# A mixer layer on eight cores: the opening reordered, gains spread by matmuls, matmuls on zeros while x comes in

### What does this kernel compute?

```python
def _rmsnorm(x, g):
    r = rsqrt(mean(x * x, axis=-1) + EPS)
    return x * r * g

proj = einsum('bsd,de->bse', _rmsnorm(x, norm_g), w_in)     # 1024 -> 3072
b_g, c_g, u, z_a, v, z_b = split(proj)                      # 512 columns each
cu = c_g * u
y_a = b_g * conv3(cu) * silu(z_a)
# four channel groups, trailing windows 2, 4, 8, 16, minus the token itself
pooled = einsum(window_mean(v) - v, pool_w)                 # a 128x128 map per group
y_b = pooled * pool_scale * silu(z_b)
y = _rmsnorm(x + concat(y_a, y_b) @ w_out, final_g)
```

### What was edited?

The gains come as one row each instead of 128 equal rows; matmuls with a column of ones spread them over the partitions, and copies take them from PSUM. The x tiles go first; each of GpSimd's first roots is followed by a weight piece; zb comes as two pieces. The small constants and states wait for the first half of zb. Tiles 4 and 5 wait for piece 7 (u, c, za, b of j = 1), tiles 6 and 7 for piece 8; before it was piece 4 (zb) and piece 5 (j = 0). The first four tiles are normalised, transposed and copied in halves, through four banks. S's v chunks follow all of block 0's. TensorE multiplies zeros between the first transposes.

```diff
-W_PIECES = [[(COL_V + 128 * g, 128)] for g in GS_DOWN] + [[(COL_ZB, 512)]] + [
+W_PIECES = [[(COL_V + 128 * g, 128)] for g in GS_DOWN] + [[(COL_ZB + 256, 256)], [(COL_ZB, 256)]] + [
     [(COL_U + 128 * j, 128), (COL_C + 128 * j, 128), (COL_ZA + 128 * j, 128), (COL_B + 128 * j, 128)]
     for j in range(4)]
...
+            def spread_gains(i):
+                pe.wait_ge(m_g, 32)
+                pe.wait_ge(p_id.sem, p_id.n("ones"))
+                t.matmul(pP[i][:, :], lhsT=ones[:, :], rhs=xt[4 + i // 2][0:1, (i % 2) * 512:(i % 2 + 1) * 512], start=True,
+                         stop=True).then_inc(pe_g.up(i), 1)
+
+            def keep_busy(n):
+
+                pe.wait_ge(d_init.sem, d_init.n("zeros"))
+                for _ in range(n):
+                    t.matmul(pP[3][:, :], lhsT=hT[1][:, 1, 0:128], rhs=hT[1][:, 0, :], start=True, stop=True)
+
+            def first_transposes(gs):
...
+                for h in range(2):
+                    pe.wait_ge(d_xs.sem, d_xs.n((gs, h)))
+                    for kc in range(4 * h, 4 * h + 4):
+                        ins = t.transpose(out=first_bank(gs, h)[:, kc - 4 * h, :], in_=xsb[gs % 2][:, kc * 128:(kc + 1) * 128],
+                                          identity=ident_bf[:, :])
+                    ins.then_inc(pe_tr.up((gs, h)), 1)
...
-            for gs in range(4):
-                transposes(gs, gs % 2, alt=(gs % 2 == 1))
+            keep_busy(6)
+            spread_gains(0)
+            spread_gains(1)
+            keep_busy(9)
+            first_transposes(0)
+            spread_gains(2)
+            keep_busy(4)
+            first_transposes(1)
+            keep_busy(6)
+            first_transposes(2)
+            keep_busy(6)
+            first_transposes(3)
+            spread_gains(3)
             for g in GS_DOWN:
                 project(0, "v", g)
-                if g == 3:
+                if g == 1:
                     transposes(16, 0)
+            for g in GS_DOWN:
                 project(S, "v", g)
...
+            for i in range(2):
+                t.dma_start(out=xt[4 + i][0:1, :], in_=gains_d[:, i * D:(i + 1) * D]).then_inc(m_g, 16)
...
-            for gs in SUBS[:5]:
-                square("x", gs)
-            evacuate(0)
-            evacuate(2)
+            square("x", 0)
+            square("x", 1)
+            first_evacuate(0)
+            square("x", 2)
+            first_evacuate(1)
+            square("x", 3)
+            first_evacuate(2)
+            first_evacuate(3)
+            square("x", 16)
+            take_fgb(2)
+            take_fgb(3)
...
             rstd("x", 0)
+            w_piece(0)
             rstd("x", 1)
-            pool.wait_ge(*x_landed(2))
-            w_piece(0)
+            w_piece(1)
             rstd("x", 2)
+            w_piece(2)
             rstd("x", 3)
-            for k in range(1, 4):
-                w_piece(k)
+            w_piece(3)
+            w_piece(4)
+            w_piece(5)
+            w_piece(6)
             t.dma_start(out=pw[:], in_=pw_d).then_inc(m_pw, 16)
             rstd("x", 16)
-            w_piece(4)
-            w_piece(5)
+            w_piece(7)
+            w_piece(8)
+            w_piece(9)
             for g in GS_DOWN:
                 window_sums(0, g)
-                if g > 0:
-                    w_piece(9 - g)
...
-            load_x(0)
-            t.dma_start(out=gb[:], in_=ng_d).then_inc(m_g, 16)
-            for gs in (1, 2, 3, 16):
+            for gs in (0, 1, 2, 3, 16):
                 load_x(gs)
+            sp.wait_ge(m_w[4], 16)
             t.dma_start(out=cw[:], in_=cw_d).then_inc(m_const, 16)
             t.dma_start(out=psc[:], in_=psc_d).then_inc(m_const, 16)
             t.dma_start(out=v_ext_s[:, :, 0:240], in_=sp_d).then_inc(m_sp, 16)
             t.dma_start(out=cu_ext_s[:, :, 0:32], in_=sc_d).then_inc(m_sc, 16)
-            t.dma_start(out=fgb[:], in_=fg_d).then_inc(m_const, 16)
-            sp.wait_ge(m_w[4], 16)
+            sp.wait_ge(pe_g.sem, pe_g.n(3))
+            sp.wait_ge(m_w[7], 16)
             load_x(4)
             load_x(5)
-            sp.wait_ge(m_w[5], 16)
+            sp.wait_ge(m_w[8], 16)
             load_x(6)
             load_x(7)
```

More of the change, by code:

```diff
@@ L104, in build_program @@
     sp_d = din("sp", [128, 4, 15 * NS]).ap()
-    ng_d = din("ng", [128, D]).ap()
+    gains_d = din("gains", [1, 2 * D]).ap()
     win_d = din("w_in", [128, W_TOT]).ap()
@@ L110, in build_program @@
     wout_d = din("w_out", [128, NKC * D]).ap()
-    fg_d = din("fg", [128, D]).ap()
     yp = dout("yp", [SEQ, D]).ap()
@@ L138, in build_program @@
         neghalf = sb("neghalf", [128, 1])
+        ones = sb("ones_row", [1, 128])
         tmpfix = sb("tmpfix", [128, 16])
@@ L172, in build_program, with first_bank @@
         pT3 = pT[:].rearrange("p (k t) -> p k t", k=NKC)
-        pO0b3 = pO[0].bitcast(BF16)[:].rearrange("p (k t) -> p k t", k=NKC)
+        first_banks = [[pT[:, 0:512], pO[0].bitcast(BF16)[:, 0:512]],
+                       [pW.bitcast(BF16)[:, 0:512], pO[1].bitcast(BF16)[:, 0:512]]]
+        def first_bank(gs, h):
+            return first_banks[gs % 2][h].rearrange("p (k t) -> p k t", k=4)
         def rows(gs):
@@ L221, in build_program @@
         for b in range(4):
-            CHUNKS += [(x, "v", g) for g in GS_DOWN for x in GROUP[b]]
+            CHUNKS += [(x, "v", g) for x in GROUP[b] for g in GS_DOWN]
             CHUNKS += [(x, "zb", g) for g in GS_DOWN for x in GROUP[b]]
@@ L228, in build_program @@
         OUTS = [0, 1, 16, 2, 3] + list(range(4, 16))
+        HALVES = [(gs, h) for gs in range(4) for h in range(2)] + [16] + list(range(4, 16))
         BG = [(x, g) for b in range(4) for x in GROUP[b] for g in GS_DOWN]
@@ L236, in build_program @@
         SQ += [("x", gs) for gs in range(12, 16)] + [("h", gs) for gs in range(8, 16)]
-        pe_tr = Count(sem("pe_tr"), SUBS)
+        pe_g = Count(sem("pe_g"), range(4))
+        pe_tr = Count(sem("pe_tr"), HALVES)
         pe_ch = Count(sem("pe_ch"), CHUNKS)
@@ L244, in build_program @@
         a_sq = Count(sem("a_sq"), SQ)
-        a_ev = Count(sem("a_ev"), [gs for gs in SUBS if gs not in (1, 3)])
+        a_g = Count(sem("a_g"), [2, 3])
+        a_ev = Count(sem("a_ev"), SUBS)
         a_ch = Count(sem("a_ch"), [c for c in CHUNKS if c[1] in ("v", "zb", "u", "za")])
         a_t1 = Count(sem("a_t1"), BJ)
-        d_init = Count(sem("d_init"), ["halo"])
-        d_xs = Count(sem("d_xs"), [0, 1, 2, 3, 16] + list(range(8, 16)))
-        d_ev = Count(sem("d_ev"), [1, 3])
+        d_init = Count(sem("d_init"), ["zeros", "halo"])
+        d_g = Count(sem("d_g"), [0, 1])
+        d_xs = Count(sem("d_xs"), [k for k in HALVES if k not in range(4, 8)])
+        d_ev = Count(sem("d_ev"), range(4))
         d_ch = Count(sem("d_ch"), [c for c in CHUNKS if c[1] in ("c", "b")])
@@ L260, in build_program @@
         d_own = Steps(sem("d_own"))
-        p_id = Count(sem("p_id"), ["neghalf", "bf"])
+        p_id = Count(sem("p_id"), ["neghalf", "ones", "bf"])
         p_rx = Count(sem("p_rx"), SUBS)
@@ L300, in _, with transposes @@
             pe = Engine(t)
-            def transposes(gs, q, alt=False):
+            def spread_gains(i):
[8 more added lines that the diff above has]
+            def first_transposes(gs):
+                pe.wait_ge(p_id.sem, p_id.n("bf"))
+                if gs >= 2:
+                    pe.wait_ge(a_ev.sem, a_ev.n(gs - 2))
+                    pe.wait_ge(d_ev.sem, d_ev.n(gs - 2))
+                for h in range(2):
[4 more added lines that the diff above has]
+                    ins.then_inc(pe_tr.up((gs, h)), 1)
+            def transposes(gs, q):
                 m = rows(gs)
-                bank = pO0b3 if alt else pT3
                 if gs in (4, 5, 6, 7):
@@ L308, in transposes @@
                     pe.wait_ge(d_xs.sem, d_xs.n(gs))
[L309 to L313, removed]
+                if gs == 16:
+                    pe.wait_ge(d_ev.sem, d_ev.n(2))
+                pe.wait_ge(a_ev.sem, a_ev.n(gs) - 1)
                 for kc in range(NKC):
-                    ins = t.transpose(out=bank[:, kc, 0:m], in_=xsb[q][0:m, kc * 128:(kc + 1) * 128],
+                    ins = t.transpose(out=pT3[:, kc, 0:m], in_=xsb[q][0:m, kc * 128:(kc + 1) * 128],
                                       identity=ident_bf[0:m, 0:m])
@@ L326, in project @@
                     pe.wait_ge(evac(was).sem, evac(was).n(was))
+                elif place < 2:
+                    pe.wait_ge(d_g.sem, d_g.n(place))
+                else:
+                    pe.wait_ge(a_g.sem, a_g.n(place))
                 piece, off, width = W_TABLE[COLS[kind] + 128 * i]
@@ L330, in project @@
                     for gs in ([16] if b == S else range(4 * b, 4 * b + 4)):
-                        if gs in (1, 3):
+                        pe.wait_ge(a_ev.sem, a_ev.n(gs))
+                        if gs < 4:
                             pe.wait_ge(d_ev.sem, d_ev.n(gs))
-                        else:
```

(49 more changed lines are left out.)

### Where does the old version spend its time?

The page is one execution under the profiler, slowest core; times in us unless marked ns, Lnnn a source line. Parts: engine busy times, 40 slices in busy tenths (PEclk is TensorE's granted clock), DMA queues, the critical chain, the costliest instruction groups (busy, mean ns, idle before and its releaser), DMA issues.

```text
span 288.8 us, 4473 instructions; the slowest of 8 cores (283.5 to 288.8 us)
## 1 busy us (share of the span) xinstructions
PE 250.0 (87%) x1388; PEld 118.3 (41%) x1388; DVE 159.5 (55%) x256; ACT 104.0 (36%) x185; POOL 110.6 (38%) x153
## 2 busy tenths in 40 slices
PE   0237669998989999999998999999989999999890
PEld 0223325544544444444443444444434444444330
DVE  0342360368665763488755743787557414555573
ACT  3171203443542356434332366054323432222131
POOL 0274985088651229860001289800012693000121
PEclk9999959999999999999999999999999999999997
DMA  6989999999600559000000790000003400000033
GB/s 162 253 177 148 162 179 205 204 206 208 127 0 3 188 191 311 9 0 2 1 2 0 260 314 10 0 1 0 3 0 124 169 4 0 2 0 1 0 138 158
DMA packets 10648, 28.33 MB, mean 98 GB/s; under 512 B 3712, under 2 KB 4736, under 8 KB 9728
## 3 DMA queue, kind: packets, MB, share of 16 engines
q1 hardware_dynamic: 8512, 19.51, 21.1%
q0 software_dynamic: 2112, 8.52, 18.1%
HBM read 27.30 MB, written 9.24 MB: 127 GB/s over the span
## 4 chain that ended last, share of the span: by engine, by line
PE 65%; POOL 10%; DMA 10%; DVE 5%; issue 5%; ACT 2%; SPq 1%; DVEq 0%; POOLq 0%; ACTq 0%
PE pP L336 43%; PE pO L378 19%; DMA w_in_bf<-w_in 6%; DMA xt<-xp 4%; POOL s2buf L774 4%; POOL s4buf L774 2%; DVE hsb L646 1%; PE pT L315 1%; POOL s8buf L774 1%; ACT junk L438 1%; POOL rx L732 1%; POOL s16buf L774 1%; POOL rx L729 1%; DVE A L625 1%; PE pW L346 1%
## 5 line engine op out<-in xcount | busy, mean ns | idle before, releaser
L336 PE MATMUL pP<-hT,w_in_bf 128*128 128x512 bf16 x768 | 176.5, 384 | 7.1 <-DMA w_in_bf<-w_in 5.1
L336 PEld LDWEIGHTS pP<-hT,w_in_bf 128*128 128x128 bf16 x768 | 74.1, 99 | 93.7 <-issue 11.6
L378 PE MATMUL pO<-w_out_bf,mix 128*128 128x512 bf16 x256 | 57.0, 379 | 3.4 <-DVE hsb L646 3.0
L729 POOL TENSOR_SCALAR rh<-ssh 128x1 f32<-128x1 f32 (+1 forms) x17 | 3.2, 190 | 130.3 <-ACT junk L438 130.3
L378 PEld LDWEIGHTS pO<-w_out_bf,mix 128*128 128x128 bf16 x256 | 24.3, 98 | 34.1 <-issue 6.5
L438 ACT ACTIVATE junk<-hsb 128x1024 bf16<-128x1024 f32 (+1 forms) x17 | 18.0, 1057 | 49.2 <-DVE hsb L646 49.2
L646 DVE TENSOR_TENSOR hsb<-pO,xt 128x512 f32<-128x512 f32 x32 | 21.7, 689 | 20.2 <-PE pO L378 20.0
L490 ACT ACTIVATE sa<-pP 128x512 f32<-128x512 f32 x16 | 9.6, 597 | 46.9 <-PE pP L336 46.9
L620 DVE TENSOR_TENSOR sa<-pP,sa 128x512 f32<-128x512 f32 x16 | 11.0, 690 | 27.7 <-PE pP L336 27.7
L655 DVE SCALAR_TENSOR_TENSOR hsb<-hsb,rh,fgb 128x1024 f32<-128x1024 f32 (+1 forms) x17 | 22.4, 1315 | 5.3 <-POOL rh L732 5.3
L566 DVE SCALAR_TENSOR_TENSOR xsb<-xt,rx,gb 128x1024 bf16<-128x1024 f32 x12 | 16.7, 1392 | 13.8 <-POOL rx L732 13.8
(11 more groups left out here) (71 smaller groups left out, 206.8 us busy)
## 6 DMA issues: line engine op xcount, KB each, us to landing
xt<-xp SPq DMA_DIRECT2D x16, 512.0 KB, 6.1
yp<-hsb SPq DMA_DIRECT2D x16, 512.0 KB, 2.9
w_in_bf<-w_in POOLq DMA_DIRECT2D x5, 1024.0 KB, 22.3
w_out_bf<-w_out POOLq DMA_DIRECT2D x2, 1024.0 KB, 36.9
w_in_bf<-w_in POOLq DMA_DIRECT2D x4, 256.0 KB, 6.9
gb<-ng SPq DMA_DIRECT2D x1, 512.0 KB, 6.8
fgb<-fg SPq DMA_DIRECT2D x1, 512.0 KB, 12.4
v_ext_s<-sp SPq DMA_DIRECT2D x1, 480.0 KB, 12.5
```

The costliest lines, as they stand in the source:

```text
L336: ins = t.matmul(bank[:, 0:n], lhsT=w_in[:, off + kc * width:off + kc * width + 128], rhs=hT_of(b)[:, kc, 0:n], start=(kc == 0), stop=(kc ...
L378: ins = t.matmul(pO[h][0:m, :], lhsT=mix_of(b)[:, kc, c0:c0 + m], rhs=w_out[:, h, kc, :], start=(i == 0), stop=(i == 7))
L729: t.tensor_scalar(out=dst[0:m, gs:gs + 1], in0=src[0:m, gs:gs + 1], scalar1=1.0 / D, scalar2=EPS, op0=ALU.mult, op1=ALU.add).then_inc(p_ow ...
```

### How long did it take before?

| what | before |
|---|---|
| time, median of 3 (range) | 291.17 (290.05 to 291.31) |
| profiled execution: its time, span of its slowest core | 290.36, 288.8 |
| TensorE matmul busy | 250.0 (87% of the span) |
| VectorE, GpSimd, ScalarE busy | 159.5, 110.6, 104.0 |
| HBM read, written | 27.30 MB, 9.24 MB |
| chain that ended last: TensorE, GpSimd, DMA, VectorE | 65%, 10%, 10%, 5% |

### Faster or slower?

The kernel now needs 7.6% more time.

The kernel became slower: 312.24 us (310.75 to 314.17, 4 runs) against 290.61 us (4 runs of before), a ratio of 1.0756 (95% interval 1.0676 to 1.0835). The profiled execution took 310.75 us, the span of its slowest core is 309.2; before it was 290.36 and 288.8.

The account below looks back on a forecast made before the run. In the opening TensorE was taken to wait for data, with block 0's lead lost to ScalarE's wait for x tiles 4 and 5. 0.9 + 2.1 us, less some vanishing stalls, gave about 1.5 us slower: 292.5 us, range 285.5 to 297.

Parts of the forecast that it names:

- the move of the pooling state: Opening loads: the pooling state goes behind the first half of zb, among the changes meant to bring zb to about 29 us.
- 21 us on the way beside the weight queue: Block 0's x tile 5: its load beside the weight queue takes 21 us, from the median 21.4 before.
- the time at which x tiles 4 and 5 are issued: Block 0: these loads wait for the second u/c/za/b piece, landing at about 39 to 40 us, instead of issue at 38.43.
- ScalarE would wait for tile 5 and eat the lead: Block 0: ScalarE's next chunk waits for the squares; TensorE idles some 11 us, its chunk moving from 61.34 to about 62.
- the lead: Block 0's opening: TensorE starts zb nine us ahead of before, and gains another two for the clock.
- The predicted landing: Block 0's x tile 5: issued at 39.5 and 21 us on its way, it lands at 60.5 us.
- The sum took over the 6.5 MB: Loads up to the second u/c/za/b piece: some 7.2 MB needed, 6.5 MB moved by 36 us, then 179 GB/s.
- The v chunks were put at 18.5 us: Block 0's opening on TensorE: v chunks start at about 18.5 us instead of 22.29.
- zb was put at 29: Block 0's opening on TensorE: zb has landed after the v chunks and starts at about 29 us instead of 38.49.
- The restart after the pause: Block 0, after TensorE's idle time: restart at the low clock costs 2.1 us more over three chunks.
- The strongest other way: Block 0: x loads land near 50 us, the lead of nine to eleven us is kept, about 281 us; faster by over 0.5%: 0.32.

### Why was the prediction right on the side and wrong in the size?

The prediction was slower, 292.5 us with a range of 285.5 to 297; measured were 312.24.

**The main cause.** The change makes two loads late that ScalarE reads one behind the other, in order, before it frees the bank that TensorE needs. The first is the conv state of the sample tokens: the change moved the loads of the two states behind the first half of zb, when the weight queue is full. This state, 64 KB in 512 pieces, then took 43.0 us from issue to landing; ScalarE stood 25.24 us for it in front of the sample tokens' first tap of the convolution, and TensorE 24.36 us behind ScalarE. Block 0's output projection began 19.2 us later (85.94 to 105.09), nearly the 20.4 us between the two profiled executions; the later blocks nearly kept their pace. The second load stood behind that one: x tiles 4 and 5, which the change makes wait for the weights of j = 1. With the states (and the two small constants beside them) put back alone the kernel took 303.31 us; with x tiles 4 to 7 put back alone 314.31 (one run), no gain, since they stand behind the states in the same queue; with both put back 287.88, and the whole loss is gone. So the states alone are worth 8.9 us, and the x tiles another 15.4 once the states are early.

**The step that failed first** was that the move of the pooling state was counted as relief for the weights only. The prediction never asked when the states would land and who needs them first, and it did not name the conv state at all. It had a price at hand, 21 us on the way beside the weight queue, but used it for the 512 KB of tile 5 only. The price goes by packets: while the pooling state was on its way the weights got 589 packets through and SyncE's queue 585, while the conv state was on its way 349 and 349. With the states loaded in a quarter of the packets, at equal bytes and issued at the same point, the conv state landed in 11.9 us and the kernel took 305.83 (one run).

**The second step that failed** was the time at which x tiles 4 and 5 are issued. The prediction said that ScalarE would wait for tile 5 and eat the lead, and with the states put back alone that is what is seen: tile 5's square at 68.52 us, TensorE's pause 17.42 us. So the side of the forecast was not mere luck: the wait that it named makes the kernel slower by itself. But with the states early the time, 303.31 us, is still above the upper end of the range, 297, so the late states are not the only thing that the sum had wrong. The predicted landing was 60.5. The 21 us on the way were right (68.52 less 47.99 is 20.5); wrong was the issue, put at 39.5 and measured at 47.99 in that run and 50.51 in the changed kernel. The sum took over the 6.5 MB that the kernel before had moved by 36 us, as if the DMA engines were as full as then. The changed kernel had moved 5.25 MB by then; at the 179 GB/s of the prediction the missing 1.26 MB are 7 us (estimate). The engines moved 47 GB/s at 14 to 22 us, against 177 before: weight piece 2 is issued at 17.00 us and pieces 3 to 6 from 19.46 on, behind roots that wait for squares, which ScalarE does behind its first copies from PSUM. For the rest, 4.89 MB had come through the weight queue by 50.4 us, when the weights of j = 1 had just landed, where the pieces up to these hold 4.33: later pieces were on their way beside them.

**The opening.** The v chunks were put at 18.5 us and came at 22.63; zb was put at 29 and came at 31.23. A lead of 7.3 us instead of nine was there when zb began. The v chunks need all four tiles, and ScalarE squared tiles 2 and 3 at 14.79 and 17.26 us (14.35 and 15.94 before): not for want of data, but behind its first copies, for which it waited 4.83 us until the first transposes were done.

**The clock.** The restart after the pause was priced at 2.1 us; it cost 1.5 (3.40 instead of 1.89 us for one chunk). The clock that the chip granted TensorE, as a share of full speed, was 0.55 at 79.0 to 82.7 us, mostly the lower level, 1.2 GHz, after 24 us without work, and 1.00 (2.4 GHz) from 82.7 to 84.0. Against 24 us of pause it is a small term.

**The strongest other way**, the whole lead kept at 281 us, did not come about either: with both loads put back the lead at zb was 7.8 us, at the za chunk of j = 1 only 2.9, and the time 287.88, 0.6% under before. In between TensorE waits for weights (2.47 and 1.83 us) and ScalarE for tile 5 (3.18 us). The matmuls on zeros did not help measurably: with both loads put back and without the zeros the kernel took 287.50 us, against 287.88 with them.

### What carries over to other kernels?

When a load is moved back to free bandwidth for others, find its first reader, and ask what stands in order behind that reader: a small load can hold everything. A load that is issued beside a deep queue of large transfers should be cut into few, long pieces, or go ahead of that queue; its bytes say little about when it lands. Two late loads that one engine meets in order hide each other: undoing one can show nothing (here 314.31 us instead of 312.24), so undo both, and each.

### What did the runs show of the hardware that was not expected?

- Two busy queues got the same number of packets, not of bytes: 589 to 585 with packets of 2.8 and 0.8 KB (1.63 and 0.46 MB), 349 to 349 with 7.2 and 0.1 KB, 150 to 150 with 7.3 and 3.7 KB.
- The conv state's landing by its surroundings: 12.3 us when issued at 5.95 us right behind the x tiles; 43.0 us behind weights in 512 pieces; 11.9 us when issued at the same point in a quarter of the pieces.
- The packets of a queue do not pass at one rate: SyncE's queue got 464 through in 3 us beside weight packets of 0.6 KB (37 to 40 us), and 349 in 15 us beside packets of 7.2 KB (52 to 67 us). That this is why the packed states took 11.9 us instead of the expected 17 is read from the traces; no run varied the size of the weight packets.
